# Delta rule projections and gate of the odd layer as three rounded products of split input and weights, with the buffers of both odd stages laid out anew

### Which function is being tuned?

```python
c_q, c_k, c_v, c_g, d_q, d_k, d_v, d_a, d_b, d_g = split_cols(h @ w_in, ODD_SIZES)
...
qkv = short_conv(jnp.concatenate([d_q, d_k, d_v], axis=-1), conv_w)   # 5 taps, then SiLU
qd, kd, vd = split_cols(qkv, (D_HEADS * D_DK, D_HEADS * D_DK, D_W))   # 4 heads of 128 each
qd = l2_norm(qd.reshape(B, T, D_HEADS, D_DK)) * (D_DK ** -0.5)
kd = l2_norm(kd.reshape(B, T, D_HEADS, D_DK))
...
o_f, s_f = delta_chunked(qd, kd, vd, g_f, beta_f, s0_f)
o_b, s_b = delta_chunked(flip(qd), flip(kd), flip(vd), flip(g_b), flip(beta_b), s0_b)
y_d = rms_norm(o_f + flip(o_b), onorm).reshape(B, T, D_W) * jax.nn.silu(d_g)
out = jnp.concatenate([y_c, y_d], axis=-1) @ w_out
```

### What was edited?

Every float32 product of the 36 projection groups and of the nine gate tiles becomes three products of rounded operands. The operand x is split into a rounded copy (high, made by ScalarE) and the rest (low = x - high, made by VectorE in place of x); the sum is high*high + high*low + low*high. The input is split once, the weights block by block between the other steps of ScalarE and VectorE. To make room for the high copies, the buffers of dpre and dsys are laid out anew. For that reason the loads of the decay rows move from the beginning of dpre behind its last store, the loads of keys and states move to the beginning of dsys, the decay factors are made after gate tiles 6, 7 and 8 instead of 4, 5 and 6, and the two clearings of a buffer by GpSimd move.

```diff
+        SPLITS = [("w", 0, 0)] + [("x", p, k) for p in range(2) for k in range(KD)] + [("w", 0, 1)] + [("x", 2, k) for k in range(KD)]
+        SPLITS += [("w", 0, 2), ("w", 1, 0)]
...
+        def split_high(act, what, a, b):
...
+            act.activation(high, raw, ACT.Copy).then_inc(sm("w_high"), 1)
+
+        def split_low(v, what, a, b):
...
+            v.wait_ge(sm("w_high"), SPLIT_AT[what, a, b])
+            v.tensor_tensor(low, raw, high.bitcast(F32), ALU.subtract).then_inc(sm("w_split"), 1)
...
+                    pe.wait_ge(sm("w_split"), SPLIT_AT["w", h, b])
                     for k in range(KD):
-                        mm = pe.matmul(ps[:, n % 3, 0:M], w[:, k, b * P:(b + 1) * P], hT[:, k, o:o + M], start=(k == 0), stop=(k == KD - 1))
+                        _, x_low, x_hi = x_parts(p, k)
+                        if h == b == 0:
+                            pe.wait_ge(sm("w_split"), SPLIT_AT["x", p, k])
+                        pe.matmul(z, w_hi[:, k, :], x_hi, start=(k == 0), stop=False)
+                        pe.matmul(z, w_hi[:, k, :], x_low, start=False, stop=False)
+                        mm = pe.matmul(z, w_low[:, k, :], x_hi, start=False, stop=(k == KD - 1))
...
-                    mm = pe.matmul(ps[:, gate_bank(t), :], hT[:, k, t * P:(t + 1) * P], w[:, k, :], start=(k == 0), stop=(k == KD - 1))
+                    pe.matmul(z, x_hi, w_hi, start=(k == 0), stop=False)
+                    pe.matmul(z, x_hi, w_low, start=False, stop=False)
+                    mm = pe.matmul(z, x_low, w_hi, start=False, stop=(k == KD - 1))
...
         def pre_act(act):
...
+            for k in range(KD):
+                split_high(act, "x", 0, k)
+            for k in range(KD):
+                split_high(act, "x", 1, k)
+            act.wait_ge(sm("yA_stored"), 128)
             for h in range(4):
                 project(h, 0)
                 if h:
+                    split_high(act, "w", h, 1)
+                    split_high(act, "w", h, 2)
                     logistic(h - 1, 2)
...
                 project(h, 6)
+                if h < 3:
+                    split_high(act, "w", h + 1, 0)
...
-                if t in (4, 5, 6):
-                    decays_act(act, 0, t - 4)
+                if t in (6, 7):
+                    decays_act(act, 0, t - 6)
+            decays_act(act, 0, 2)
             phase_signal(act)
...
         def pre_dve(v):
...
             for h in range(4):
                 if h:
+                    split_low(v, "w", h, 1)
+                    split_low(v, "w", h, 2)
                     values(h - 1)
                 convolve(h, 0)
...
                 norm(h, 0)
+                if h < 3:
+                    split_low(v, "w", h + 1, 0)
...
         def pre_sp(sp, n):
             phase_seen(sp, n)
-            for n in range(NG):
-                for i in range(2):
-                    rows_load(sp, 0, n, i)
...
-            states_load(sp, 0)
+            for n in range(NG):
+                for i in range(2):
+                    rows_load(sp, 0, n, i)
             turned_load(sp, 0)
             values_load(sp, 0)
-            keys_load(sp, 0)
...
         def odd_sp(sp, n):
             phase_seen(sp, n)
+            states_load(sp, 0)
+            keys_load(sp, 0)
```

More of the change, by code:

```diff
@@ L114, in sem @@
             return ctx.enter_context(nc.semaphore(name))
+        con_base = (nc.sbuf_base + 31) // 32 * 32
         con = sb("con", NCONST)
@@ L1095, in gateA_act @@
                 act.activation(g_sl[n % 2][:, 0:m], ps[:, n % 2, 0:m], ACT.Silu).then_inc(sm("gA_silu"), 1)
+                if l == 1 and n == 9:
+                    split_high(act, "w", 0, 0)
                 if l == 1 and n == 6:
@@ L1109, in gateA_dve @@
                 v.tensor_tensor(y, g_sl[n % 2][:, 0:m], y, ALU.mult).then_inc(sm("gA_done"), 1)
+                if l == 1 and n == 10:
+                    split_low(v, "w", 0, 0)
                 if n == 6:
@@ L1327, in fin_pe @@
                         if t == 0:
-                            pe.wait_ge(sm("w_split"), 2 * KD * l + KD * j + k + 1)
+                            pe.wait_ge(sm("w_split"), (2 * KD + len(SPLITS)) * l + KD * j + k + 1)
                         z = ps[:, 2 + 2 * (t % 2) + j, :]
@@ L1395, in fin_dve @@
                 for k in range(KD):
-                    v.wait_ge(sm("w_high"), 2 * KD * l + KD * j + k + 1)
+                    v.wait_ge(sm("w_high"), (2 * KD + len(SPLITS)) * l + KD * j + k + 1)
                     v.tensor_tensor(low[j][:, k, :], raw[j][:, k, :], w_high[j][:, k, :].bitcast(F32),
@@ L1794, in backbone @@
         c_w = er_.take(60)
-        c_g, c_gc, c_beta, c_gb, c_eg, c_er, c_nb, c_dec = (er_.take(N72) for _ in range(8))
+        c_beta, c_gb, c_eg, c_er, c_nb, c_dec = (er_.take(N72) for _ in range(6))
+        early = Region(OUT_AT - 9464)
+        c_g, c_gc = early.take(N72), early.take(N72)
+        assert early.at <= NT * QW
         er3 = Region(er_.at)
@@ L1801, in backbone @@
         c_t = er3.take(NT * 8)
-        c_gcT = Region(OUT_AT - 3 * P).take(P)
+        c_gcT = con[:, CONST_AT["cos"][0]:CONST_AT["cos"][0] + P]
         def tiles_of(ap):
@@ L1808, in both_ways @@
             return ap.rearrange("p (i t n) -> p i t n", i=2, n=P)
-        zr = Region(er_.at)
+        HI_AT = (er_.at + 7) // 8 * 8
+        Z_AT = HI_AT + KD * T
+        hT_high = rounded("hT_high", HI_AT, KD * T)
+        W_AB = [2312, 2312 + KD * P]
+        zr = Region(Z_AT)
         zp = zr.take(3 * NZ).rearrange("p (b n) -> p b n", b=3)
@@ L1815, in backbone @@
         z_sq = Region().take(2 * NC2)
-        g_out = [Region(2 * T + 8 + QW * n).take(QW) for n in range(2)]
         z_rn = z_sq
-        zo = Region(OUT_AT + 4 * T)
+        e_sig = [Region(QW * n).take(QW) for n in range(2)]
+        g_out = [Region(QW * (2 + n)).take(QW) for n in range(2)]
+        zo = Region(23040)
         z_qT, z_kT, z_k, z_v = (zo.take(T) for _ in range(4))
-        assert zr.at <= OUT_AT and zo.at <= GATE_AT
+        GB_AT = [None, None, zo.at, (zr.at + 7) // 8 * 8] + [W_AB[0] + 512 * n for n in range(4)]
+        assert GB_AT[3] + 512 <= 23040 and GB_AT[2] + 512 <= GATE_AT + 3072 and W_AB[1] + KD * P <= early.at
+        con_r = nc.alloc_sbuf_tensor_at("con_r", [P, NCONST], F32R, offset=con_base)
+        rope_r = con_r[:, CONST_AT["cos"][0]:CONST_AT["cos"][0] + 2 * NS * HD]
+        gb_high = [rope_r[:, 0:512], rope_r[:, 512:1024]] + [rounded(f"gb_high{k}", GB_AT[k], 512)[:, :] for k in range(2, KD)]
+        w_ab = [rounded(f"w_ab{n}", W_AB[n], KD * P)[:, :] for n in range(2)]
         free_ring = wring[:, chunk_no["gb1"] % RING, :]
         hT_flat = hT[:, :, :].rearrange("p k t -> p (k t)")
-        even = Region(OUT_AT)
-        pairs = [[even.take(2 * T) for _ in range(4)], [hT_flat[:, 2 * T * n:2 * T * n + 2 * T] for n in range(4)]]
-        d_A, d_Q, d_Z, d_W = ([both_ways(pairs[par][n]) for par in range(2)] for n in range(4))
+        zone1, zone2 = Region(HI_AT), Region(Z_AT)
+        s_group = [zone1.take(2 * T), zone1.take(2 * T), free_ring[:, T:3 * T]]
+        d_Z0, d_W0, d_A0, d_Q0 = zone1.take(2 * T), zone1.take(2 * T), zone2.take(2 * T), zone2.take(2 * T)
+        assert zone1.at == Z_AT
+        odd = [hT_flat[:, 2 * T * n:2 * T * n + 2 * T] for n in range(4)]
+        d_A, d_Q, d_Z, d_W = ([both_ways(x), both_ways(y)] for x, y in zip((d_A0, d_Q0, d_Z0, d_W0), odd))
         lo_ = Region()
         ob_0 = lo_.take(T)
-        d_qT = [lo_.take(T), free_ring[:, 0:T]]
+        d_k = tiles_of(lo_.take(T))
         d_gate = tiles_of(lo_.take(T))
@@ L1832, in backbone @@
         assert lo_.at <= NT * QW
[L1833 to L1840, removed]
+        hi_ = Region(23040)
+        d_K = both_ways(hi_.take(2 * T))
+        d_kT = [zone2.take(T), hi_.take(T)]
+        d_qT = [zone2.take(T), free_ring[:, 0:T]]
+        d_v = [tiles_of(zone2.take(T)), tiles_of(d_v1)]
+        hi_.take(144)
+        ob_h = [tiles_of(ob_0), tiles_of(hi_.take(T))]
+        vn_ = Region(22528)
+        d_vn = [[vn_.take(P) for _ in range(2)] for _ in range(2)]
+        assert zone2.at <= zr.at <= 22528 and vn_.at <= 23040
         NG = 3
         GC = 6 * CH
-        sr = Region(even.at)
         s_XZ, s_kb, s_R, s_Zc, s_cross = [], [], [], [], []
[L1846 to L1850, removed]
+        for group in s_group:
             s_XZ.append(group[:, 0:2 * GC])
@@ L1857, in backbone @@
         s_U = [x[:, 0:3 * CH] for x in s_R]
-        n_sq = sr.take(5 * P)
+        n_sq = hi_.take(4 * P)
         n_st = Region(GATE_AT + 3200).take(27)
-        n_sq2 = free_ring[:, 3 * T:3 * T + 4 * P]
-        assert sr.at <= GATE_AT + 3200
+        n_sq2 = free_ring[:, 3 * T:3 * T + 5 * P]
+        assert hi_.at <= GATE_AT + 3200
         rope_tables = con[:, CONST_AT["cos"][0]:CONST_AT["cos"][0] + 2 * NS * HD]
@@ L2026, in gates_load, with dh_slot, w_parts, x_parts @@
```

(126 more changed lines are left out.)

### What did one profiled run look like?

How to read it: one execution, slowest core, us unless ns; L and a number is a source line. 1 busy time by engine, 2 the same in 40 slices (tenths; PEclk the granted TensorE clock), 3 DMA queues, 4 the chain that set the end, 5 groups by cost and what they waited for, 6 DMA issues and landing times.

```text
span 1985.9 us, 30734 instructions
## 1 busy us (share of the span) xinstructions
PE 1778.1 (90%) x12708; PEld 1116.5 (56%) x12708; DVE 868.6 (44%) x1609; ACT 715.1 (36%) x1514; POOL 329.1 (17%) x325
## 2 busy tenths in 40 slices
PE   3995999989899999899996998999999969888898
PEld 1663444335455554477564664555555468878686
DVE  1577555301122234523565451225545265665532
ACT  2461444430122212422452444224445344554321
POOL 0000667660000000000000344000000043222000
PEclk8996999989899999999998898999999999999899
DMA  8102000011100026153302000322221321223032
GB/s 330 45 1 88 1 1 1 1 55 77 64 1 1 1 89 216 70 192 126 100 11 77 1 1 12 115 76 80 80 91 72 111 92 46 91 76 125 9 122 93
DMA packets 68601, 140.94 MB, mean 71 GB/s; under 512 B 6165, under 2 KB 32089, under 8 KB 68334
## 3 DMA queue, kind: packets, MB, share of 16 engines
q1 hardware_dynamic: 47342, 80.05, 11.8%
q0 software_dynamic: 8640, 33.75, 4.8%
q10 hardware_dynamic: 12480, 25.17, 3.5%
HBM read 107.71 MB, written 31.17 MB: 70 GB/s over the span
## 4 chain that ended last, share of the span: by engine, by line
PE 76%; DVE 7%; issue 5%; ACT 5%; DMA 3%; POOL 2%; DVEq 1%; POOLq 1%; ACTq 0%; SPq 0%
PE ps L2070 9%; PE ps L1081 7%; PE ps L557 6%; PE ps L941 3%; PE ps L1500 3%; PE ps L1139 3%; PE ps L568 3%; PE ps L1526 3%; PE ps L1332 3%; PE ps L1334 3%; PE ps L1333 3%; PE ps L926 3%; PE ps L903 3%; DVE work L972 2%; PE ps L927 2%
## 5 line engine op out<-in xcount | busy, mean ns | idle before, releaser
L877 POOL TENSOR_TENSOR work<-gg,work 128x512 f32<-128x512 f32 (+3 forms) x208 | 227.4, 1114 | 215.5 <-ACT gg L1040 174.8
L972 DVE TENSOR_REDUCE work<-ps 128x1 f32<-128x512 f32 (+2 forms) x272 | 145.0, 563 | 124.6 <-PE ps L903 123.0
L2070 PE MATMUL ps<-hT,wring 128*128 128x384 f32 x576 | 188.2, 486 | 0.7 <-DVEq L185 0.7
L1040 ACT ACTIVATE gg<-ps 128x512 f32<-128x512 f32 (+3 forms) x256 | 128.9, 517 | 150.6 <-PE ps L927 88.7
L2070 PEld LDWEIGHTS ps<-hT,wring 128*128 128x128 f32 x576 | 108.7, 191 | 73.5 <-DVEq L185 0.9
L1081 PE MATMUL ps<-hT,wring 128*128 128x512 f32 (+1 forms) x384 | 132.7, 506 | 4.3 <-DVEq L185 4.3
L557 PE MATMUL ps<-wring,hT 128*128 128x512 f32 x288 | 130.0, 605 | 3.3 <-ACT hT L430 3.3
L903 PE MATMUL ps<-kA,qA 128*128 128x128 f32 (+3 forms) x336 | 115.0, 380 | 17.0 <-DVE window_r L960 5.9
L941 PE MATMUL ps<-gg,work 128*64 128x512 f32 (+3 forms) x512 | 122.6, 559 | 0.9 <-ACT gg L1040 0.9
L1332 PE MATMUL ps<-hT_r,f_yh 128*128 128x512 f32 x288 | 117.4, 408 | 6.1 <-DVE wring_r L1397 6.1
L926 PE MATMUL ps<-qA,kA 128*128 128x512 f32 (+3 forms) x256 | 110.3, 431 | 12.6 <-ACT gg L1040 9.4
(11 more groups left out here) (384 smaller groups left out, 3274.8 us busy)
## 6 DMA issues: line engine op xcount, KB each, us to landing
work<-in_w_mod ACTq DMA_DIRECT2D x10, 2048.0 KB, 13.1
work<-in_x_sample SPq DMA_DIRECT2D x16, 512.0 KB, 7.1
wring<-in_w_in_even POOLq DMA_DIRECT2D x4, 2048.0 KB, 9.8
out_y_sample<-work SPq DMA_DIRECT2D x16, 512.0 KB, 3.1
work<-out_y_sample SPq DMA_DIRECT2D x16, 512.0 KB, 4.7
wring<-in_w_in_odd POOLq DMA_DIRECT2D x3, 2048.0 KB, 9.0
wring<-in_w_in_odd POOLq DMA_DIRECT2D x12, 512.0 KB, 7.0
yA_gated<-work SPq DMA_DIRECT2D x8, 576.0 KB, 2.8
```

The lines of the kernel that those rows point to most:

```text
L877: mm = pool.tensor_tensor(to, pT[2 * (i % 2) + j][:, 0:(qb - qa) * P], to, ALU.add)
L972: v.tensor_reduce(dst, src, AX.X, ALU.max).then_inc(sm("mx_used"), 1)
L1040: act.activation(pT[2 * (i % 2) + j][:, 0:n], ps[:, ST_BANKS[j], 0:n], ACT.Exp, scale=0.125).then_inc(sm("p_done"), 1)
L2070: mm = pe.matmul(ps[:, n % 3, 0:M], w[:, k, b * P:(b + 1) * P], hT[:, k, o:o + M], start=(k == 0), stop=(k == KD - 1))
```

### What were the times without the change?

| what | value |
|---|---|
| median of 3 runs | 1983.1 us (1982.23 to 1985.65) |
| profiled execution: its own time | 1987.75 us |
| profiled execution: span | 1985.9 us |
| mean granted TensorE clock (share of full speed) | 0.954 |
| PE busy | 1778.1 us (90%) |
| PEld busy | 1116.5 us (56%) |
| DVE busy | 868.6 us (44%) |
| ACT busy | 715.1 us (36%) |
| stretch of the 36 projection groups | 1308.7 to 1519 us |
| stretch of the nine gate tiles | 1521 to 1588 us |

### What was predicted before the run?

TensorE was taken to set the pace where the change acts: 37 us saved in projections and 13 in the gate, 50 us, less 17 us coming back, gives 33 us off: 1951 us, between 1940 and 1972 us in 8 cases of 10.

### Faster or slower?

The kernel now needs 1.2% less time.

The changed kernel took 1959.2 us (median of four runs, 1957.98 to 1959.93) against 1983.1 us for the kernel before. A fourth run of the kernel before, slow at 2980.9 us, is left out here as in the 1983.1 us. The ratio to the runs of the kernel before is 0.9876, with a 95% interval of 0.9857 to 0.9896: faster by 1.2%, about 24 us. The span of the profiled execution is 1957.1 us. The two profiled executions lie 28.8 us apart, but 4.5 us of that stand ahead of the change: the last product of the stage before dpre started at 1307.7 us before and at 1303.2 us after, in code that is the same but for the first weight split at its end, and 4.1 us of it are there already at 434 us (the first product of that line). From there on the distance is about 24 us, as in the medians.

The account below looks back on a forecast made before the run.

Parts of the forecast that it names:

- The price of a rounded product: Projections and gate on TensorE: three products cost 0.525 us at 384 columns, 0.685 us at 512; saves 37 and 13 us.
- The way to a slower kernel: Projections: 384 columns cost as much as 512, losing 9 us; about 1996 us; chance of slower by over 0.2%: 0.08.
- The new waiting on each head: Each head's added three copies and three subtractions press on its convolution-to-square chain: 2 us new waiting each, 8 us in all.
- The start: Start of projections: TensorE waits for the first splits, the input's split running only just ahead of it; about 4 us.
- The handover: After the gate: last decay factors come after the last gate tile, keys and clearings later; about 5 us.

### Why was the prediction right in direction and size, and where it was off?

The forecast was 1951 us, between 1940 and 1972 us, as 50 us off TensorE less 17 us that come back. Measured were 1959.2 us: 48 us off TensorE, and 24 us came back. The main cause of the gain is that three rounded products are cheaper than one in float32: with the projections alone put back to float32 products, and all splits, waits and buffers of the change kept, the kernel took 1982.5 us, the time of before.

**The price of a rounded product** was sized well. Forecast were 0.175 us for 384 columns, an estimate from the 0.228 us of 512 columns; the trace has 0.173 us. The projections saved TensorE 36 us (37 forecast) and the gate 11.8 us (13 forecast): the forecast had taken the old prices from busy time, 0.653 and 0.865 us, and the products started 0.645 and 0.859 us apart, while three rounded products of 512 columns cost 0.695 us (0.685 forecast). The way to a slower kernel, that 384 columns cost as much as 512, did not happen.

The Trainium skill's page "FP8 and Floating Point Precision" states, in its section "TensorE Precision Notes", that true FP32 takes four passes through the array. The trace comes near it: the 0.645 us of a float32 product are 3.7 times the 0.173 us of a rounded one.

**The new waiting on each head** was the term that was mis-sized. Forecast were 2 us in each of four heads, 8 us in all; about 15.6 us came back there. The first head's sums of squares for the norm waited 3.4 us. The heads then followed each other after 49.4, 49.3 and 47.7 us, where TensorE's own work is 44.9 us (53.9 us less 72 times 0.125 us): that is 4.5, 4.4 and 2.8 us more. Another 0.5 us stand before the last sums. Two chains were uncovered. The norm's sums wait for convolution, sigmoid, SiLU product and square: with the convolution cut from five taps to one, their wait fell from 6.7 to 0.5 us and the kernel took 1945.2 us. The turning of the previous head's keys waits for ScalarE, where two copies of weights now stand ahead of the sigmoid: with the weight splits cut to an eighth this wait fell from 5.5 to 2.2 us, half of the 3.4 us before the first head's sums went too, and the kernel took 1949.6 us. With both cut, the heads came every 45.0 us. The chain of waits that ended last in the changed kernel (columns: start, length, engine and line) shows the second case: the first copy of weights (L2089), the second in the 0.95 us behind it, the sigmoid in three steps (L2202 to L2206), the copies of a product group and of the keys, then PE:

```profile
1408.17 1.05 ACT w_ab L2089
1409.22 0.95 ACTq L2203
1410.17 1.06 ACT work L2202
...
1411.29 1.17 ACT work L2204
...
1412.53 1.17 ACT work L2206
1413.70 0.38 ACT work L2195
1414.08 0.49 ACT work L2224
...
1414.61 0.33 PE ps L2117
```

How near the chain stands showed when two of the three products were left out of the projections: 100 us of TensorE's work were gone, and the kernel became only 6.8 us faster than the changed one, with TensorE's granted clock down to 0.72 to 0.76 in the heads. The forecast had named this chain and seen it press on a head of 46 us; it had not counted that a wait also costs clock. Of the three stretches of halved clock, 5 us together, two stand in the heads and cost 3.4 of the 15.6 us.

**The start** was put at 4 us and was 4.3 us. From the last product of the stage before to the first head's sums, 33.8 us passed; before it were 32.1 us, and with 48 products cheaper by 0.125 us 26.1 us would remain. Of these 7.7 us, 3.4 us are the wait of the first sums, counted above; the rest is a wait of 3.6 us for the first split (0.7 us for another reason before) and 1.5 us of halved clock. In the chain before that first split ScalarE loads a function table for 1.28 us; it did so before as well, but TensorE's first projection did not wait for it then.

**Gate and handover.** Of the gate's saving of 11.8 us, 10.4 us arrived, with 1 us more waiting for the turned keys. The handover, the late decay factors, keys and clearings, was put at 5 us. The last decay factors delay VectorE's first work in the next stage (dsys) by 1.6 us, and the rest of the kernel took 2.3 us longer; but in the changed kernel and the runs made from it, whose code there is the same, the rest took 389.0 to 393.5 us, so no more than that delay is shown. That the keys come later was not tried by itself.

The whole adds up: 4.3 us at the start, 15.6 in the heads, 1.4 in the gate and 2.3 behind it are 23.6 of the 24 us that came back.

### What carries over to other kernels?

When the engine that sets the pace gets cheaper work, the saving ends at the next chain: lay out the whole chain of the other engines per round before counting on it (here 42 to 43 us per head, an estimate: the 46.8 us measured with two products left out, less 4.1 us by which the sums were slower there; TensorE's own work is 45 us). A margin of a few us was not enough here: what counts is when in the round each step is waited for, and the change put its copies and subtractions right ahead of such steps. Cutting the suspects one at a time and then together shows whether they feed one wait or two.

### What did the runs show of the hardware that was not expected?

A short wait could cost more than itself. In the changed kernel, after waits of 3.6 and 1.8 us, rounded products of 384 columns started 0.320 us apart in place of 0.173 us, and after a wait of 3.4 us the six sums took 3.90 us in place of 2.2 us. That lasted 3.0 to 3.7 us each time, at a granted clock of 0.50 to 0.55 (1.2 in place of 2.4 GHz for most of it). The same waits of up to 1.8 us in front of the turned keys (L2117) were followed by none in the other two heads, and by none in three heads of the run with a convolution of one tap, so what decides it stays open. Timeline of PE in the third head of the changed kernel (columns: start, length, then the instruction and the wait before it), 1.2 us after such a wait, and where the clock came back:

```profile
1414.61 0.33 PE L2117 MATMUL ps<-con,work 128*128 128x128 f32 x1 [1.82 <-ACT work L2224]
...
1415.91 0.53 PE L2144 MATMUL ps<-hT_high,wring_r 128*128 128x384 f32 x1
...
1419.33 0.34 PE L2146 MATMUL ps<-hT_high,wring_r 128*128 128x384 f32 x1
```

The Trainium skill's page "TensorE: Matmul & The Clock Gate" states in its section "Wait — 56ns, not 53.3ns?" that back-to-back products start their columns divided by the clock apart, with about 2.5 ns more at full clock. For 384 columns that is, as an estimate from the page, 320 ns at half clock and 162.5 ns at full clock. The trace agrees at half clock (0.320 us) and is 11 ns longer at full clock (0.173 us). Every product here has a weight load of its own; whether that is the reason, no run shows.

The stage ahead of the changed ones, nearly the same code in all kernels, started its last product between 1301.0 and 1308.0 us of the span in the seven profiled executions: a difference of spans below 7 us is not read from one profile of each.
